# Key pages, the samples' softmax and the logits' contraction re-placed in a hybrid attention and GLA step

### What does this kernel compute?

```python
def mixer_inputs(h, ...):
    z = rms_norm(h, norm_w) @ w_in                      # 1024 -> all splits
    dq, dk, dv, dg, gq, gk, gv, gg, ga = split(z)
    dq, dk = rms_norm(dq, q_norm_w), rms_norm(dk, k_norm_w)
    lg = log_sigmoid(ga @ gla_wa2 + gla_ba) / 16        # the logits: rank 16 -> 4 heads x 64
    ...
def diff_attn_sample(q, k, v, cache_k, cache_v, page_table, lam, rel_bias):
    kp, vp = cache_k[page_table], cache_v[page_table]   # 32 pages of 128 tokens
    s = concat(q @ kp, q @ k) * scale + bias            # for both maps of each head
    a = softmax(s); p = a[:, :, 0] - lam * a[:, :, 1]
    return p[..., :past] @ vp + p[..., past:] @ v
def gla_chunk(S, q, k, v, lg):
    b = cumsum(lg)
    o = (q * exp(b)) @ S + (q decay k, causal) @ v
    S_new = exp(b_last) * S + (k * exp(b_last - b)).T @ v
    ...
h + concat(normed, gated o_d and o_g) @ w_out
```

### Which lines change?

The pages whose scores are taken in own units 8 to 17 go from 18 (2, 2, 2, 2, 2, 1, 1, 2, 2, 2) to 14 (1, 1, 1, 1, 1, 1, 2, 2, 2, 2), those behind key units from 14 (4, 4, 3, 3) to 18 (3 behind each of units 0 to 5). The samples' softmax (new scores, maximum, its spread, sums) is one key unit later, the value pages are spread over units 9 to 17 instead of 8 to 17, the samples' GLA products go from behind unit 5 into the middle of unit 7, and the first chunk products from behind unit 6 behind unit 7. The second chunk products stay behind unit 8. The tiles of the logits' products are padded with zero rows of weights from 48 and 17 to 96 rows, and their load is issued earlier.

```diff
-GSTACK = 32 + 16
+GSTACK = 96
...
-    wa2_lo = a1.take("wa2_lo", [17, CB], F32R)
+    wa2_lo = a1.take("wa2_lo", [GSTACK, CB], F32R)
...
-    PAGE_COUNTS = (2, 2, 2, 2, 2, 1, 1, 2, 2, 2), (4, 4, 3, 3)
+    PAGE_COUNTS = (1, 1, 1, 1, 1, 1, 2, 2, 2, 2), (3, 3, 3, 3, 3, 3)
...
-    A_AFTER = {6: (0, 1), 8: (2, 3)}
+    A_AFTER = {7: (0, 1), 8: (2, 3)}
...
-    NEW_IN, MXT_AFTER, MXB_IN, LSB_AFTER = 6, 6, 7, 9
-    VALUES_AFTER = {n: range((n - 8) * NPAGES // (NKV - 8), (n - 7) * NPAGES // (NKV - 8)) for n in range(8, NKV)}
+    NEW_IN, MXT_AFTER, MXB_IN, LSB_AFTER = 7, 7, 8, 10
+    VALUES_AFTER = {n: range((n - 9) * NPAGES // (NKV - 9), (n - 8) * NPAGES // (NKV - 9)) for n in range(9, NKV)}
...
+        sp.dma_start(wa2b[:], wa2_d).then_inc(gate_in, 16)
         sp.dma_start(tab[:], tab_d).then_inc(table_in, 16)
         sp.dma_start(c4, c4_d).then_inc(table_in, 16)
         load_x(2)
-        sp.dma_start(wa2b[:], wa2_d).then_inc(gate_in, 16)
...
-        pool.tensor_tensor(wa2_lo[:], wa2b[0:17, :], wa2_hi[0:17, :].bitcast(F32), ALU.subtract).then_inc(gate_in, 1)
+        pool.tensor_tensor(wa2_lo[:], wa2b[:], wa2_hi[:].bitcast(F32), ALU.subtract).then_inc(gate_in, 1)
...
             pe.matmul(bank[0:r, 7, 0:CB], ga_t[:, g % 2, 0:r], wa2_hi[:], start=True, stop=False)
-            pe.matmul(bank[0:r, 7, 0:CB], ga_t[0:17, g % 2, 0:r], wa2_lo[:], start=False, stop=True).then_inc(logit_done, 1)
+            pe.matmul(bank[0:r, 7, 0:CB], ga_t[:, g % 2, 0:r], wa2_lo[:], start=False, stop=True).then_inc(logit_done, 1)
...
                 if k == HK - 1 and n == NEW_IN:
                     score_new()
+                    sample_products()
...
-            if n == 5:
-                sample_products()
...
-            dve.tensor_tensor(ga_t[32:GSTACK, g % 2, 0:r], bank[0:16, 6, 0:r], ga_t[0:16, g % 2, 0:r].bitcast(F32),
+            dve.tensor_tensor(ga_t[32:48, g % 2, 0:r], bank[0:16, 6, 0:r], ga_t[0:16, g % 2, 0:r].bitcast(F32),
...
-            if n == 6:
+            if n == NEW_IN:
                 sample_masks()
...
-                                          arr(gla_wa2)[0]]))}
+                                          arr(gla_wa2)[0], np.zeros((48, CB), np.float32)]))}
```

More of the change, by code:

```diff
@@ L1014, in score_new, with sample_products @@
             ins.then_inc(new_done, 1)
+        def sample_products():
+            pe.wait_ge(factor_done, 1)
+            pe.wait_ge(es_out, NG)
+            for hh in range(H):
+                g = slice(DK * (hh % 2), DK * (hh % 2) + DK)
+                ins = pe.matmul(bank[0:TS, 5 + hh % 2, hh // 2 * TS:(hh // 2 + 1) * TS], fs[g, 1, hh // 2, :],
+                                fs[g, 0, hh // 2, :], start=True, stop=True)
+            ins.then_inc(a_done, 1)
         def key_unit(n):
@@ L1036, in key_unit @@
             ins.then_inc(k_done, 1)
[L1038 to L1046, removed]
         def chunk_products(heads):
```

### What did one profiled run look like?

How to read it: one execution, slowest core, us unless ns; L and a number is a source line. 1 busy time by engine, 2 the same in 40 slices (tenths; PEclk the granted TensorE clock), 3 DMA queues, 4 the chain that set the end, 5 groups by cost and what they waited for, 6 DMA issues and landing times.

```text
span 332.1 us, 6749 instructions; the slowest of 8 cores (320.3 to 332.1 us)
## 1 busy us (share of the span) xinstructions
PE 309.0 (93%) x2681; PEld 272.9 (82%) x2681; DVE 192.2 (58%) x422; ACT 157.4 (47%) x334; POOL 86.5 (26%) x82
## 2 busy tenths in 40 slices
PE   8897999999988899997889999999998999999996
PEld 8676899897877789985679789787776888999996
DVE  3578899875687776654437752152547435452464
ACT  2777766734486355552433343224542434446330
POOL 0220022120259754656510363563000000000000
PEclk9999999999999799999999998999999999999999
DMA  7987979121458999965560353667000001442202
GB/s 205 266 287 173 200 245 227 37 67 57 120 178 253 278 306 311 318 207 182 154 225 0 90 147 104 187 153 291 2 2 5 2 0 62 162 128 63 67 0 67
DMA packets 17731, 48.40 MB, mean 146 GB/s; under 512 B 3176, under 2 KB 6592, under 8 KB 17700
## 3 DMA queue, kind: packets, MB, share of 16 engines
q1 hardware_dynamic: 12580, 31.18, 32.4%
q0 software_dynamic: 5120, 16.78, 16.6%
HBM read 46.54 MB, written 2.20 MB: 147 GB/s over the span
## 4 chain that ended last, share of the span: by engine, by line
PE 58%; DVE 18%; ACT 9%; issue 4%; POOL 4%; another core or an unknown queue 3%; DMA 3%; SPq 0%; DVEq 0%; ACTq 0%
PE bank L743 8%; PE bank L745 7%; PE bank L744 7%; PE bank L749 6%; PE bank L750 6%; PE bank L1207 3%; DMA xraw<-x 3%; PE bank L774 2%; POOL wl L724 2%; PE bank L1167 2%; PE bank L781 2%; PE bank L777 2%; POOL page L714 2%; ACT e L1508 2%
## 5 line engine op out<-in xcount | busy, mean ns | idle before, releaser
L743 PE MATMUL bank<-wh,xt_s 128*128 128x256 f32 x256 | 76.2, 298 | 0.0
L745 PE MATMUL bank<-wl,xt_s 128*128 128x256 f32 x256 | 72.9, 285 | 0.6 <-issue 0.6
L744 PE MATMUL bank<-wh,xt_s 128*128 128x256 f32 x256 | 72.8, 284 | 0.0
L743 PEld LDWEIGHTS bank<-wh,xt_s 128*128 128x128 f32 x256 | 49.0, 192 | 4.3 <-issue 3.6
L745 PEld LDWEIGHTS bank<-wl,xt_s 128*128 128x128 f32 x256 | 49.2, 192 | 0.8 <-issue 0.8
L744 PEld LDWEIGHTS bank<-wh,xt_s 128*128 128x128 f32 x256 | 49.2, 192 | 0.0
L1587 DVE TENSOR_TENSOR wl<-raw,wh 128x1024 fp32r<-128x1024 f32 (+1 forms) x27 | 34.1, 1266 | 19.2 <-ACT wh L1279 13.6
L714 POOL DMA_INDIRECT page<-kpool,idx x32 | 34.9, 1091 | 34.7 <-PE bank L856 14.7
L749 PE MATMUL bank<-xt_s,wh 128*128 128x264 f32 x144 | 38.9, 304 | 4.2 <-POOL wl L724 3.9
L714 POOL DMA_INDIRECT page<-vpool,idx x32 | 31.7, 989 | 41.2 <-PE bank L1101 32.4
L750 PE MATMUL bank<-xt_s,wl 128*128 128x264 f32 x144 | 36.8, 290 | 0.0
(11 more groups left out here) (346 smaller groups left out, 671.2 us busy)
## 6 DMA issues: line engine op xcount, KB each, us to landing
raw<-w SPq DMA_DIRECT2D x34, 512.0 KB
xraw<-x SPq DMA_DIRECT2D x8, 512.0 KB, 10.2
xr<-xf SPq DMA_DIRECT2D x6, 512.0 KB, 11.2
raw<-w SPq DMA_DIRECT2D x2, 544.0 KB
skew_d<-band_d SPq DMA_DIRECT2D x4, 192.0 KB
xres<-xt SPq DMA_DIRECT2D x1, 528.0 KB, 3.5
yt<-ys SPq DMA_DIRECT2D x4, 132.0 KB
bias<-skew_d SPq DMA_DIRECT2D x2, 256.0 KB, 4.9
```

What stands on the lines that cost most here:

```text
L743: pe.matmul(out, ah, bh, start=start, stop=False)
L744: pe.matmul(out, al, bh, start=False, stop=False)
L745: return pe.matmul(out, ah, bl, start=False, stop=stop)
```

### How fast was the old version?

| what | value |
| --- | --- |
| time, median of 3 runs | 334.2 us (332.72 to 357.5) |
| the profiled execution's own time | 334.21 us |
| span of its slowest core | 332.1 us (core 5; all cores 320.3 to 332.1) |
| TensorE busy | 309.0 us, 93% |
| VectorE, ScalarE, GpSimd busy | 192.2, 157.4, 86.5 us |
| mean granted TensorE clock, core 5 | 0.990 of full speed |
| chain that ended last | PE 58%, DVE 18%, ACT 9%, issue 4%, POOL 4%, DMA 3% |

### What was expected?

The prediction took TensorE, busy 93% of the span, as the bound where the change acts. Its terms, 3.5 + 1.8 + 1.0 - 0.7 - 0.8 = 4.8 us less, gave 329.4 us, 8 times in 10 between 325.5 and 333.0 us.

### What happened to the run time?

Run time went up by 1.4%.

The changed kernel takes 338.7 us (median of 4 runs, 338.3 to 339.1) against 335.2 us of the kernel before beside it: ratio 1.0145, 95% interval 1.0109 to 1.0180. The forecast was 329.4 us. Measured a second time, beside the kernel with the filled wait further down, the ratio was 1.0193 (1.0138 to 1.0248).

What follows compares the result with a forecast made beforehand.

Steps and rivals of the forecast that it cites:

- the one on the key pages: Key stage: three pages a unit, four more fetched ahead, remove waits of 1.8 and 1.0 us; two more page blocks cost 0.7.
- The logits: Two small products between full ones: 96 rows cut four steps from 1.06 to 0.6 us, nine times; 3.5 us counted.
- The softmax: Second chunk products behind unit 8: a new wait of 0.8 us for VectorE's masks; values still end in the same unit.
- The rival that the prediction named: Units 8 to 10: masks, subtraction and sums in a row on VectorE delay other work some 3 us each; 338 us.

### Why was the prediction wrong?

**The main cause.** The change made the kernel 1.45% slower because, with 14 pages in the own stage and 18 behind key units, the fifth group of four pages opens behind key unit 0 in PSUM bank 3, which the third group still holds; ScalarE copies that group out only at the end of its work for the unit. TensorE stood 3.7 us there, on all eight cores, and then ran at a lowered clock, 0.50 in the next 2.6 us on four cores with the slowest among them, 0.68 to 0.79 on the others. With the old page counts and all else as changed the loss was gone (332.8 us, ratio 0.9992). With nothing altered but the order of the banks the ratio to the kernel before fell from 1.0145 (1.0193 in a second measurement) to 1.0006, a return of 4.6 to 6.2 us. With the wait left in place and filled with dummy products it fell from 1.0193 to 1.0102, so by these middle values about half of the cost was the clock; the intervals (1.0138 to 1.0248, 1.0069 to 1.0135) leave that share rough.

**The step that failed** is the one on the key pages. The prediction said that a moved product costs TensorE the same elsewhere, that only waits and gaps count, and that pages moved behind key units fill gaps: 1.8 us and 1.0 us gained, 0.7 us lost. It counted the waits of the kernel before, and did not ask which waits the new order would make. It also read the 2.1 us before page products as waits for the gathers; all four stops lie inside a page's products, where the code waits for no gather, so the 1.8 us had no ground. A group of pages has a chain behind it (ScalarE's copy, TensorE's turn, ScalarE's copy out) before its bank is free, and the counts set in which unit each step falls. It could be read from the code: page 16 opens group 4 (the fifth), bank 3 belongs to group 2 (the third) too, and ScalarE's copy of group 2 had moved from an own unit to the end of key unit 0. With the banks changed, the page counts came out at no gain at all: 1.0006 against 0.9992 with the old counts, where 2.1 us less were forecast. Waits for normed keys fell (on the slowest core from 1.6 to 0.6 us), but the stops among page products stayed (1.7 us), and others came. Waits for a gather grew where there had been next to none: on cores 0 to 3, at most 0.2 us before, one of 4.3 us on core 0 of the changed kernel and 1.4 to 1.5 us on cores 2 and 3. What these cost the slowest core no run shows.

**The clock** was in no term of the sum. After 3.69 us without a product the granted clock was 0.50 through the next 2.6 us of steady work and 0.56 in the 3 us behind, on the slowest core; with the wait filled, it stayed at 1.00, and page product to turned keys took 3.41 us instead of 5.58. In the Trainium skill, page "TensorE: Matmul & The Clock Gate", Part 1, the throttled state is the default, and activity releases it; the trace agrees, with its 0.50 behind the idle stretch.

**The logits**: the mechanism was right, the size was not. The forecast was 3.5 us less; the 96 rows with their earlier load, alone, measured 2.1 us less (0.8 to 3.5). The step between the small products fell from about 0.30 us to 0.12 us, about as forecast (0.15). But on the slowest cores TensorE's waits for the gate's inputs rose from 0.8 to 2.0 us, for the first tile's decay from 1.1 to 1.6, and 0.4 us for key parts came new: what TensorE saved in the first stage it partly waited for VectorE. Around the last tile's two products nothing was left of it: the four steps took 1.19 us instead of 1.06. The last state product started 2.3 us earlier (87.1 to 84.75 us on the same core). In the Trainium skill, page "TensorEngine Tiling (Array Packing)", section "Key Properties", a change of tiling mode drains TensorE; the trace agrees in so far as the expensive steps were those beside products of 48 and 17 rows, and were gone with 96; that a drain made them expensive no run shows.

**The softmax**: the new wait of 0.8 us for the masks came as forecast (0.82 us, before the second chunk products). Not forecast was a wait of 1.0 us for the sums, which VectorE makes behind the second masks. The softmax, chunk products and values together cost about 1.9 us (0.9992 against 0.9936, intervals that overlap) where 0.8 us had been counted.

**The rival that the prediction named**, softmax steps on VectorE that outweigh the gains, had the right direction but not the right cause: what it names cost some 1.9 us together, not the 5.1 to 6.7 us that the page counts cost (1.0145 and 1.0193 against 0.9992 with the old counts). That its 338 us lies next to the 338.7 measured is chance.

**Still open**: in the changed kernel TensorE also stood 2.4 us before the new tokens' scores on its slowest core (0.5 to 0.6 us on cores 0 to 3), until ScalarE had copied the last group out. With the banks changed and that group one unit earlier the wait was gone, yet the kernel measured 1.0044 against 1.0006: TensorE stood elsewhere, for nothing that the profile shows. In the profile of every kernel here such stops (100 to 210 us) stand almost only on the cores of one die, the die of the slowest core; what makes them no run shows.

### What carries over to other kernels?

When work is moved between stages of a hand-ordered kernel, list for each buffer it uses who frees it, and where that engine's own program has the freeing step; a copy that stood far ahead can land at the end of a long chain. Count the waits that the new order makes, not only those of the old one that go. Price an idle stretch of TensorE of some microseconds at its length plus the slow unit behind it: here 3.7 us and another 2.2 us. The 2.4 us before the new tokens' scores had no such price: the granted clock of the same core was 1.00 in the 2.6 us behind.

### What did the hardware show unexpectedly?

A single wait of 3.7 us halved the clock for most of a unit, on the slowest core, in a kernel whose TensorE is busy 91% of the time, and 3.84 us of useless products in its place made the kernel 0.9% faster. Products with 96 rows of contraction cost 0.12 us a step between full products, those with 48 and 17 rows about 0.30 us.
